# Softmax probabilities normalised on VectorE before their transpose, and the attention gate zb kept features by tokens

### What does this kernel compute?

```python
qa, ka, va, gfl, gbl, za, qb, kb, vb, zb, ma, mb = jnp.split(h @ w_in, split_points(), axis=-1)

def one(qblk):
    s = jnp.einsum('bqkgd,bskd->bkgqs', qblk, k).astype(jnp.float32) * scale
    p = jax.nn.softmax(s, axis=-1)
    return jnp.einsum('bkgqs,bskd->bqkgd', p.astype(v.dtype), v)
...
    return (o * jax.nn.silu(zb)) @ w_branch_b
...
    merged = jax.nn.sigmoid(ma) * ya + jax.nn.sigmoid(mb) * yb
    return x + merged @ w_out
```

### What does the change do?

VectorE inverts the row sums of a unit and multiplies its probabilities by them before TensorE turns them. The zb blocks of the projection are computed features on partitions, stored and fetched so; silu and the product with the attention output are done in that layout. The turns of zb and the products with the inverse sums are gone. The number of GLA background tiles done by some steps moves by one, so that pairs of tiles are not cut.

```diff
+GLA_DONE = [u + (u % NT in (1, 5)) for u in GLA_DONE]
...
-    zb = sb("zb", [P, NT, D], R_ACT + NT * D * 4)
+    zb = sb("zb", [P, KT, TOK], R_ACT + NT * D * 4)
...
-                    fetch(zb, J_ZB + k - 3, (k - 3) * BGW, D, s.zb_in)
+                    fetch_features(zb, J_ZB + k - 3, k - 3, s.zb_in)
...
-                    background(done[n - 1] if n else GLA_FIRST, done[n])
+                    begin, features = done[n - 1] if n else GLA_FIRST, GLA_FIRST + max(J_ZB - 2 * h - 1, 0) * KT * NT
+                    background(begin, min(done[n], features))
+                    feature_background(max(begin, features), done[n])
...
                 def turn_p(n):
-                    pe.wait_ge(s.exp_done, at("exp_done"))
+                    pe.wait_ge(s.p_scaled, at("p_scaled"))
...
-                background(0, KT * NT)
+                feature_background(0, KT * NT)
...
-                gemm_branch(*o_parts, va_second, half_free=False, enter=after_attention)
-                pe.wait_ge(s.ob_ready, at("ob_ready"))
-                gemm_branch(*o_parts, half_of(zb, 0), first=2)
-                pe.wait_ge(s.turn_free, at.peek("turn_free", 2))
-
-                gemm_branch(*b_parts, half_of(zb, 1), half_free=False)
+                gemm_branch(*o_parts, lambda: pe.wait_ge(s.turn_free, at.peek("turn_free", 2)), va_second, after_attention)
+                gemm_branch(*o_parts)
+                pe.wait_ge(s.b_low, at("b_low", NT))
+
+                gemm_branch(*b_parts, lambda: pe.wait_ge(s.b_low, at("b_low", NT)))
                 gemm_branch(*b_parts)
...
-                        some = view(zb, (k - 2) // 2 * HALF + k % 2 * (NT // 2) * D, (D, NT // 2), (1, HALF))
+                        some = view(zb, (k - 2) * (NT * BGW), (1, NT * BGW))
                         A(some, some, ACT.Silu).then_inc(s.zb_ready, 1)
...
+                def scale_p(n):
+
+                    h, u = divmod(n, UNITS)
+                    dve.wait_ge(s.exp_done, at("exp_done"))
+                    parts = 1 if u < NTP else 2
+                    w = HALF // parts
+                    first = (g * GROUP + h) * NT + u
+                    V.reciprocal(st[:, 2, first:first + parts], st[:, 1, first:first + parts]).then_inc(s.dve_chain, 1)
+                    dve.wait_ge(s.dve_chain, at("dve_chain"))
+                    for i in range(parts):
+                        some = pr[:, n % 2, i * w:(i + 1) * w]
+                        last = V.tensor_scalar(some, some, st[:, 2, first + i:first + i + 1], None, ALU.mult)
+                    last.then_inc(s.p_scaled, 1)
...
                 for n in range(2):
                     row_max(n)
+                scale_p(0)
                 for n in range(total):
+                    if n + 1 < total:
+                        scale_p(n + 1)
                     if n + 2 < total:
                         row_max(n + 2)
                     lower_part(n)
...
-            def gate_inverse():
...
             def gated(half):
+                if half == 0:
+                    dve.wait_ge(s.o_summed, at.peek("o_summed", 0))
+                dve.wait_ge(s.zb_ready, at("zb_ready", 2))
                 for t in range(NT + 1):
                     if t < NT:
-                        dve.wait_ge(s.turned, at("turned"))
-                        some = q[:, t, half * HALF:(half + 1) * HALF]
-                        V.tensor_tensor(some, bank(6 + t % 2), some, ALU.mult).then_inc(s.b_gated, 1)
+                        some = view(q, t * D + half * HALF, (P, 4), (1, P))
+                        V.tensor_tensor(some, some, view(zb, half * 4 * TOK + t * P, (TOK, 4), (1, P)), ALU.mult).then_inc(s.b_gated, 1)
...
-                gate_inverse()
-                for g in range(2):
-                    for some in range(2):
-                        dve.wait_ge(s.zb_ready, at("zb_ready"))
-                        out = view(zb, g * HALF + some * (NT // 2) * D, (D, NT // 2), (DH, AH // 2), (1, DH))
-                        inverse = view(st, 2 * NSTAT + g * (AH // 2) * NT + some * (NT // 2), (1, NT // 2), (NT, AH // 2), (0, DH))
-                        last = V.tensor_tensor(out, out, inverse, ALU.mult)
-                last.then_inc(s.ob_ready, 1)
                 merge(0, False)
                 gated(0)
```

More of the change, by code:

```diff
@@ L296, in __init__ @@
         self.gla_o = sem("gla_o")
-        self.ob_ready = sem("ob_ready")
+        self.p_scaled = sem("p_scaled")
+        self.b_low = sem("b_low")
         self.b_gated = sem("b_gated")
@@ L640, in background, with feature_background @@
                         last.then_inc(s.w_used, 1)
-            def gate_background(start, stop):
+            def feature_background(start, stop, ends=False):
                 u = start
@@ L665, in gate_background, with gemm_branch @@
                         last.then_inc(s.w_used, 1)
-                    elif k == KT - 1 and t % 2 == 0:
+                    elif ends and k == KT - 1 and t % 2 == 0:
                         last.then_inc(s.bg_done, 1)
-            def gemm_branch(m_hi, m_lo, turns=None, first=0, half_free=True, after=None, enter=None):
+            def gemm_branch(m_hi, m_lo, half_wait=None, turns=None, enter=None):
                 pieces = [(c, piece) for c in range(4) for piece in range(2)]
@@ L674, in gemm_branch @@
                     pe.wait_ge(s.w_lo_done, at("w_lo_done"))
-                    if k == KT // 2 and not half_free:
-                        pe.wait_ge(s.turn_free, at.peek("turn_free", 2))
+                    if k == KT // 2 and half_wait:
+                        half_wait()
                     for c, piece in pieces:
@@ L693, in gemm_branch @@
                             last.then_inc(s.gemm_ready, 1)
-                        if turns and first <= k < first + 3 and piece == 1 and c % 2 == 1:
-                            turns(2 * (k - first) + c // 2)
+                        if turns and k < 3 and piece == 1 and c % 2 == 1:
+                            turns(2 * k + c // 2)
                     (last if k < KT - 1 else pe.drain()).then_inc(s.w_used, 1)
-                    if after:
-                        after(k)
                 at.skip("drained", NT)
@@ L911, in attention_group @@
                     scores(n)
-                gate_background(18 if g == 0 else 0, ATT_FIRST[g])
+                feature_background(18 if g == 0 else 0, ATT_FIRST[g], ends=True)
                 for n in range(total):
@@ L927, in attention_group @@
                         values(n - 1)
-                    gate_background(done[n - 1] if n else ATT_FIRST[g], done[n])
+                    feature_background(done[n - 1] if n else ATT_FIRST[g], done[n], ends=True)
                     at.skip("pt_lo_ready", 1)
                 if g + 1 < KVH:
-                    gate_background(done[-1], done[-1] + 4)
+                    feature_background(done[-1], done[-1] + 4, ends=True)
                     values(total - 1)
                     turn_queries(g + 1, 0, range(4, NT), pt_bank(total + 1))
-                    gate_background(done[-1] + 4, BG_TILES)
+                    feature_background(done[-1] + 4, BG_TILES, ends=True)
                     return
                 for t in range(2, NT):
-                    gate_background(done[-1] + 2 * t - 4, done[-1] + 2 * t - 2)
+                    feature_background(done[-1] + 2 * t - 4, done[-1] + 2 * t - 2, ends=True)
                     if t == 3:
@@ L940, in attention_group @@
                     turn_step(va[:, t, 0:HALF], t, 0)
-                gate_background(done[-1] + 2 * NT - 4, BG_TILES)
+                feature_background(done[-1] + 2 * NT - 4, BG_TILES, ends=True)
             def after_attention(t):
@@ L999, in _ @@
                 turn_queries(0, 0, range(4, NT), pt_bank(1))
-                gate_background(0, 8)
+                feature_background(0, 8, ends=True)
                 turn_keys()
-                gate_background(8, 18)
+                feature_background(8, 18, ends=True)
                 for g in range(KVH):
@@ L1099, in gated_hi @@
                 act.wait_ge(s.b_gated, at("b_gated"))
-                at.skip("turned", 1)
                 A(b_hi[half][:, :, t * P:(t + 1) * P], view(q, t * D + half * HALF, (P, 4), (1, P)), ACT.Copy).then_inc(s.turn_hi, 1)
@@ L1972, in attention_group @@
                     low_queries(0, range(4, NT), pt_bank(total + 1))
-            def gate_inverse():
-                dve.wait_ge(s.o_summed, at.peek("o_summed", 0))
-                V.reciprocal(st[:, 2, 0:NT * AH], st[:, 1, 0:NT * AH]).then_inc(s.dve_chain, 1)
-                dve.wait_ge(s.dve_chain, at("dve_chain"))
             def gated(half):
+                if half == 0:
+                    dve.wait_ge(s.o_summed, at.peek("o_summed", 0))
+                dve.wait_ge(s.zb_ready, at("zb_ready", 2))
                 for t in range(NT + 1):
                     if t < NT:
-                        dve.wait_ge(s.turned, at("turned"))
```

(6 more changed lines are left out.)

### Where does the old version spend its time?

How to read it: one execution, slowest core, us unless ns; L and a number is a source line. 1 busy time by engine, 2 the same in 40 slices (tenths; PEclk the granted TensorE clock), 3 DMA queues, 4 the chain that set the end, 5 groups by cost and what they waited for, 6 DMA issues and landing times.

```text
span 1920.0 us, 37165 instructions
## 1 busy us (share of the span) xinstructions
PE 1869.9 (97%) x14384; PEld 1691.8 (88%) x14384; DVE 1002.5 (52%) x1376; ACT 943.9 (49%) x1891; POOL 682.3 (36%) x688
## 2 busy tenths in 40 slices
PE   7999999999999999999999999999999999999997
PEld 6989999999888888888899899999998888888886
DVE  5113566669765654436341145657796555553444
ACT  4214555533677775523441245554337777753334
POOL 3433133258322222324653333222771221232254
PEclk9999999999999999999999999999999999999999
DMA  5322222522112114332432122225221121261334
GB/s 178 88 55 62 70 78 62 181 80 61 55 47 64 49 53 146 133 126 77 136 104 71 47 65 74 66 75 186 78 55 50 47 67 45 75 208 62 121 99 143
DMA packets 112745, 169.85 MB, mean 88 GB/s; under 512 B 15696, under 2 KB 77008, under 8 KB 112592
## 3 DMA queue, kind: packets, MB, share of 16 engines
q1 hardware_dynamic: 100640, 135.83, 23.7%
q10 hardware_dynamic: 11952, 31.86, 4.3%
HBM read 136.19 MB, written 31.46 MB: 87 GB/s over the span
## 4 chain that ended last, share of the span: by engine, by line
PE 89%; DVE 4%; ACT 3%; issue 3%; ACTq 1%; DMA 0%; POOL 0%; DVEq 0%
PE ps L636 9%; PE ps L637 8%; PE ps L638 8%; PE ps L597 7%; PE ps L599 6%; PE ps L598 6%; PE ps L689 4%; PE ps L690 4%; PE ps L691 4%; PE ps L660 4%; PE ps L659 4%; PE ps L661 4%; PE ps L850 4%; PE ps L889 3%; PE ps L903 2%
## 5 line engine op out<-in xcount | busy, mean ns | idle before, releaser
L1512 POOL TENSOR_TENSOR w_lo<-w_raw,w_hi 128x256 fp32r<-128x256 f32 (+1 forms) x560 | 581.0, 1045 | 1193.3 <-ACT w_hi L1037 1192.4
L1037 ACT ACTIVATE w_hi<-w_raw 128x256 fp32r<-128x256 f32 (+1 forms) x560 | 273.7, 496 | 536.7 <-PE ps L599 225.3
L636 PE MATMUL ps<-w_hi,act_hi 128*128 128x256 f32 x1344 | 389.0, 289 | 6.1 <-ACT stg L1052 4.8
L637 PE MATMUL ps<-w_lo,act_hi 128*128 128x256 f32 x1344 | 380.0, 283 | 0.0
L638 PE MATMUL ps<-w_hi,act_lo 128*128 128x256 f32 x1344 | 380.0, 283 | 0.0
L636 PEld LDWEIGHTS ps<-w_hi,act_hi 128*128 128x128 f32 x1344 | 257.2, 191 | 11.4 <-issue 8.4
L637 PEld LDWEIGHTS ps<-w_lo,act_hi 128*128 128x128 f32 x1344 | 257.6, 192 | 0.2
L638 PEld LDWEIGHTS ps<-w_hi,act_lo 128*128 128x128 f32 x1344 | 257.4, 192 | 0.0
L659 PE MATMUL ps<-act_hi,w_hi 128*128 128x512 f32 (+1 forms) x512 | 177.3, 346 | 0.5 <-ACT stg L1052 0.5
L1929 DVE TENSOR_REDUCE st<-ps 128x1 f32<-128x512 f32 (+1 forms) x160 | 109.9, 691 | 124.1 <-PE ps L879 123.6
L660 PE MATMUL ps<-act_lo,w_hi 128*128 128x512 f32 (+1 forms) x512 | 173.2, 338 | 0.0
(11 more groups left out here) (195 smaller groups left out, 4207.0 us busy)
## 6 DMA issues: line engine op xcount, KB each, us to landing
w_raw<-in_w_in SPq DMA_DIRECT2D x352, 128.0 KB, 2.1
proj<-stg ACTq DMA_DIRECT2D x36, 768.0 KB, 3.5
w_raw<-in_w_in SPq DMA_DIRECT2D x80, 256.0 KB, 2.7
w_raw<-in_w_out SPq DMA_DIRECT2D x64, 256.0 KB, 2.6
w_raw<-in_w_branch_a SPq DMA_DIRECT2D x32, 256.0 KB, 3.1
w_raw<-in_w_branch_b SPq DMA_DIRECT2D x32, 256.0 KB, 2.7
q<-proj SPq DMA_DIRECT2D x8, 768.0 KB, 8.4
zb<-proj SPq DMA_DIRECT2D x8, 768.0 KB, 9.8
```

Source lines behind the costliest of these rows:

```text
L636: mm(out, act_hi[:, k, tok], w_hi[:, k % RING, 0:BGW], start=(k == 0 and t % 2 == 0), stop=False, skip_group_check=True)
L637: mm(out, act_hi[:, k, tok], w_lo[:, k % RING, 0:BGW], start=False, stop=False, skip_group_check=True)
L1037: A(w_hi[:, slot, 0:width], w_raw[:, slot, 0:width], ACT.Copy).then_inc(s.w_hi_done, 1)
L1512: G.tensor_tensor(w_lo[:, slot, 0:width], w_raw[:, slot, 0:width], w_hi[:, slot, 0:width].bitcast(F32), ALU.subtract).then_inc(s.w_lo_done, 1)
```

### What were the times without the change?

| what | before |
|---|---|
| median time | 1922.16 us |
| profiled execution | 1922.24 us |
| its span | 1920.0 us |
| TensorE (PE) busy | 1869.9 us, 97% |
| VectorE (DVE) busy | 1002.5 us, 52% |
| ScalarE (ACT) busy | 943.9 us, 49% |
| GpSimd (POOL) busy | 682.3 us, 36% |
| granted TensorE clock | 0.998 |
| share of TensorE in the chain that ended last | 89% |
| VectorE, row maximum, 128x512 | 691 ns, x160 |
| VectorE, low part pt_lo, 128x512 | 689 ns |
| VectorE, inverse into zb, 128x1536 | 2539 ns, x8 |
| two background tiles, six matmuls of 256 columns, start to start | 0.72 us (379.74 to 380.46) |
| two background tiles as one, three matmuls of 512 columns | 0.70 us (607.19 to 607.89) |

### What was predicted before the run?

The prediction took TensorE, busy for 97% of the span, to bound the kernel. From 1922.2 us it subtracted 13.4 us of gains and added 9.4 us of new waits: about 1918 us, range 1907 to 1931.

### Faster or slower?

Change in run time: +0.89%.

The change makes the kernel slower: 1940.09 us against 1922.28 us before, ratio 1.0089 with a 95% interval of 1.0077 to 1.0101. The profiled execution has a span of 1937.7 us, 17.7 us over the 1920.0 us of before.

A forecast was written before the change was run, and what follows sets the result against it.

The forecast's parts named there:

- The gain from the turns: Branch stage: each dropped turn of zb saves TensorE 0.45 us, 12 in each of 2 layers, about 10.8 us.
- that from the wider matmuls: zb blocks: 256-column matmuls become pairs of 512, 0.72 to 0.70 us for two tiles, some 2.6 us saved.
- The mechanism of the loss: Where queries are turned: scaling and row maximum stand ahead of pt_lo on VectorE, waiting for the exponential; 8 to 9 us.
- these 12 waits: TensorE's existing waits for q_hl at turns of queries, 7.0 us in all; 0.7 us more forecast at each.
- new waits at the starts of groups: Attention: TensorE was to wait newly where groups start, about 1 us.
- hidden because VectorE was about half busy: Most of the 110 us of added reciprocals and scalings on VectorE was to cost no time outside turns of queries.
- other side: First group: VectorE's loop exceeds short steps, TensorE waits at nearly every one; some 25 us instead of 10, 1934 us.
- The work itself: VectorE, between exponential and turn of probabilities: 160 reciprocals and scalings at 0.69 us, 110 us.

### Why was the prediction wrong?

The forecast was 1918 us, and 1940.09 us was measured, 0.9% slower than before and outside the range. The main cause is the normalisation of the probabilities on VectorE: it makes the two attention stages 29.3 us longer together (258.3 to about 273 us each). Without it, and with all the rest of the change kept, the kernel takes 1910.82 us and the attention is back to 258.3 us.

It costs this through VectorE's queue, and hardly through the longer way from exponential to turn (the transposition of the probabilities on TensorE). With the same scalings at the same place, but TensorE waiting for none of them, the kernel still took 1939.01 us. The queue carries three chains: exponential to scaling to turn of the next unit; scores to row maximum to the next exponential; and the copy of the turned probabilities (pt_hi, by ScalarE) to their low part (pt_lo), with the low part of the turned queries behind it. Whatever stands first holds the rest, even while it only waits. In the changed kernel VectorE sat idle for 0.32 us ahead of a reciprocal until the exponential ended, with a row maximum behind it whose scores were already finished and that ran during the exponential before the change, and pt_lo came 0.81 us after pt_hi instead of 0.03. The Trainium skill says in "PSUM — Partial Sum Buffer", section "Engine vs sequencer instructions", that VectorE's queue is strictly first in, first out; the trace agrees with that, by those 0.32 us.

Point by point:

- **The gain from the turns was right, that from the wider matmuls only in part.** The forecast was 10.8 us less from the dropped turns of zb and 2.6 us from background matmuls of 512 columns. The two branch stages became 10.4 us shorter together. GLA and rope became 2.5 us shorter in both layers together, but 1.47 us of that is one pause of TensorE in the first layer of the kernel before, which no wait explains and which the second layer doesn't have; about 1.0 us is left for the change, and that the sum agrees is in part luck.
- **The mechanism of the loss was right in the main where queries are turned.** The prediction named it: the scaling and the row maximum stand ahead of pt_lo and wait for the exponential. The wait is not all of it: with the row maximum put ahead of the scaling at these places alone, the steps after units 3, 6 and 8 of the second group were still 0.11, 0.58 and 0.49 us longer than before the change, against 0.65, 0.51 and 0.78 us.
- **The step that failed is the size of that loss: "0.7 us more at each of these 12 waits, 8 to 9 us", and "about 1 us of new waits at the starts of groups" for all else.** The 12 were the places at which TensorE already waited. All 24 turns of queries within the groups were near enough to the edge: TensorE's wait for the low part of the queries went from 7.0 us at 12 places to 23.1 us at 24. From turn to turn the 24 steps grew by 15.6 us together, 0.65 us each, which is the size per place that was forecast, at twice the places.
- **The other 13.7 us come from steps without queries, which I took as hidden because VectorE was about half busy.** Exponential, scaling, row maximum and the next exponential form a loop of about 2.3 us, and two short steps in a row don't fit it: the step after unit 10 of a group kept its 2.09 us, but the one after unit 11 went from 1.60 to 1.85 us in the fourth group of a layer. In the second and third it went to 2.30 us, as there the scaling ahead of it took 0.93 us instead of 0.49 while GpSimd ran; four such steps make 1.8 us, by an estimate from this difference. By the starts in the two traces some 9 us of the 13.7 stand at turns of probabilities, and some 4 us at the products with the values, for which pt_lo came late. The "other side" of the prediction had this loop, but only for the first group, and at 1934 us; it came in all groups, on top of the waits for queries.
- **The work itself was sized rightly in sum** (110 us forecast, 113 us measured). That is partly luck, since one operation of 0.69 us was put for a pair: a scaling of 512 columns took 0.52 us and its reciprocal 0.16 us, and where a unit has two scalings of 256 columns they took 0.35 us each. The work isn't nothing: with one column scaled in place of all, 213 ns instead of 524 ns each, the kernel took 1922.25 us and the attentions were 12.6 us longer than before instead of 29.3.

None of the orders tried undid the loss. With the row maximum always ahead of the scaling the kernel took 1950.59 us, because the scaling then waited for scores that come after the turn of the same step, a loop of 2.49 us. With the scaling behind pt_lo it took 2047.97 us in one run. With the maximum ahead only where queries are turned it took 1935.23 us in one run. I had expected 1916 us of the first of these; that a simple exchange would free both chains was wrong.

What stays open: how the 12.6 us divide between the reciprocal, the fixed part of an operation and the wait, and whether another division of the background tiles over the steps would hide more. Neither was tried.

### What carries over to other kernels?

An engine's busy share says little about what it can take in addition: VectorE was at 52%, 113 us were added to its work in the attention, and 29 us came out at the end, because its order is fixed and each step of TensorE has its own length. Before an operation is put into an in-order queue, write down what it waits for, what stands behind it, and the shortest step that the loop has to fit into; count all places of a kind, not only those that show a wait already. And where a change has two halves, measure them alone: here one was worth about 11 us and the other cost 29.

### What was not expected of the hardware?

Small operations on VectorE have a large fixed part: one column of 128 partitions took 213 ns to scale, 256 columns 351 ns and 512 columns 524 ns, and a reciprocal of one column 164 ns. The Trainium skill says in "VectorE: DVE Perf Modes", section "The TRN2 errata — SBUF-src ops pay a fixed extra latency per instruction", that VectorE's operations on SBUF data run slower than specified by a fixed cost per instruction; the three sizes agree with a fixed part, of about 0.2 us.

A scaling also took longer when GpSimd was at work. In the changed kernel all 12 scalings of 512 columns that started while a GpSimd instruction ran took 0.59 to 0.94 us, and the other 116 about 0.49; the 524 ns are the mean of both. With the scaling behind pt_lo it was 29 of 128. No run changes what GpSimd does, so the traces show only that the two go together.

TensorE's listed waits understate the loss. Those for the low part of the queries, for the exponential or the scaled probabilities, and for pt_lo were 7.0, 1.7 and 0.4 us before, 9.1 us in all, and are 23.1, 7.0 and 1.5 us after, 31.6 us in all. They grew by 22.5 us, while the attentions grew by 29.3 us. A matmul of 256 columns is shown for 0.28 us and the next starts after 0.12 us, so the first part of a wait behind one lies within the modelled end of the last matmul. With 42 waits listed instead of 18, that makes some 4 us, by an estimate from these figures; where the rest lies isn't shown.
